# Expert weights in 16 KB packets and 2 MB transfers, with a reordered expert loop that sums in PSUM

**Profiler page.** One profiled execution on the slowest core, in us unless ns is written; L12 is line 12 of the kernel. 1 busy time (PEld: TensorE's weight loads), 2 busy tenths in 40 slices (PEclk: granted clock), 3 DMA queues, 4 the chain that ended last, 5 costly groups with the idle time before them and its releaser, 6 DMA issues.

```text
span 1163.3 us, 12986 instructions
## 1 busy us (share of the span) xinstructions
PE 1042.6 (90%) x4967; PEld 447.3 (38%) x4967; DVE 311.4 (27%) x566; ACT 163.5 (14%) x321; POOL 8.9 (1%) x21
## 2 busy tenths in 40 slices
PE   4999987899999989898989989898989898989996
PEld 4866554443434333333332324242333333333432
DVE  2366533321212121212121212020212212121214
ACT  1013332101010101010101010101010101010101
POOL 0000100000000000000000000000000000000000
PEclk9999979899999999999999999999999999989999
DMA  8667106599997999999999999999999999999992
GB/s 262 251 255 287 73 15 243 239 416 416 419 417 307 421 416 419 417 417 418 417 419 417 419 415 421 414 423 414 422 413 422 414 422 413 422 413 418 418 418 107
DMA packets 78850, 423.66 MB, mean 364 GB/s; under 512 B 8356, under 2 KB 8372, under 8 KB 45972
## 3 DMA queue, kind: packets, MB, share of 16 engines
q1 hardware_dynamic: 76788, 422.09, 89.1%
q10 hardware_dynamic: 2048, 1.39, 0.6%
HBM read 422.40 MB, written 1.05 MB: 364 GB/s over the span
## 4 chain that ended last, share of the span: by engine, by line
PE 44%; SPq 23%; DMA 22%; DVE 4%; issue 4%; ACT 2%; ACTq 1%; POOL 0%; POOLq 0%; DVEq 0%
DMA dn_ring<-in_w_down_dram 22%; PE psum L698 15%; SPq L244 14%; PE psum L712 10%; SPq L248 9%; PE psum L527 5%; PE psum L606 3%; PE psum L668 2%; PE psum L503 2%; PE psum L533 2%; PE psum L684 1%; PE psum L561 1%; PE psum L688 1%; ACT shared L482 1%; DVE shared L1025 0%
## 5 line engine op out<-in xcount | busy, mean ns | idle before, releaser
L698 PE MATMUL psum<-gu_ring,shared 128*64 128x512 f32 x2048 | 444.8, 592 | 0.0
L712 PE MATMUL psum<-dn_ring,shared 128*64 128x512 f32 x1024 | 244.8, 627 | 60.9 <-DMA dn_ring<-in_w_down_dram 44.8
L698 PEld LDWEIGHTS psum<-gu_ring,shared 128*64 128x64 f32 x2048 | 143.4, 137 | 283.3 <-issue 277.6
L1022 DVE TENSOR_SCALAR shared<-psum 128x512 f32<-128x512 f32 x32 | 22.1, 692 | 710.1 <-PE psum L698 710.1
L712 PEld LDWEIGHTS psum<-dn_ring,shared 128*64 128x64 f32 x1024 | 73.2, 143 | 211.9 <-issue 137.1
L1011 DVE TENSOR_TENSOR xres<-xres,psum 128x1024 f32<-128x1024 f32 x66 | 79.9, 1212 | 9.4 <-PE psum L684 9.4
L480 ACT ACTIVATE shared<-shared 128x512 f32<-128x512 f32 x32 | 20.1, 630 | 423.7 <-DVE shared L1022 423.7
L684 PE MATMUL psum<-shared 64*128 64x512 f32 x264 | 69.9, 628 | 0.8 <-ACT shared L475 0.8
L668 PEld LDWEIGHTS psum<-shared,hmix 128*128 128x128 f32 x544 | 64.9, 199 | 13.3 <-issue 12.1
L668 PE MATMUL psum<-shared,hmix 128*128 128x128 f32 x544 | 68.1, 286 | 1.1 <-DVE shared L968 1.1
L503 PE MATMUL psum<-ident,shared 128*128 128x128 f32 (+1 forms) x245 | 44.7, 291 | 23.0 <-DVE shared L1029 12.9
(11 more groups left out here) (141 smaller groups left out, 433.6 us busy)
## 6 DMA issues: line engine op xcount, KB each, us to landing
gu_ring<-in_w_gate_up_dram SPq DMA_DIRECT2D x256, 1024.0 KB, 20.2
dn_ring<-in_w_down_dram SPq DMA_DIRECT2D x128, 1024.0 KB, 11.5
gu_ring<-in_w_in_dram SPq DMA_DIRECT2D x12, 1024.0 KB, 20.4
dn_ring<-in_w_out_dram SPq DMA_DIRECT2D x4, 1024.0 KB, 8.2
xres<-in_x_dram SPq DMA_DIRECT2D x2, 512.0 KB, 5.2
out_dram<-hmix SPq DMA_DIRECT2D x2, 512.0 KB, 2.6
dn_ring<-in_b_gate_up_dram ACTq DMA_DIRECT2D x3, 256.0 KB, 12.6
gu_ring<-in_final_norm_w_dram SPq DMA_DIRECT2D x1, 512.0 KB, 3.9
```

The costliest lines, as they stand in the source:

```text
L698: last = mm(bank[2 + b][CAP * c:CAP * (c + 1), :], xg[:, k, CAP * half:CAP * (half + 1)], gu_ring[:, s, w0:w0 + 512], start=False, stop=(k ...
L712: last = mm(bank[4][CAP * c:CAP * (c + 1), :], actT[:, a0:a0 + CAP], dn_ring[:, q, w0:w0 + 512], start=False, stop=(k == KT - 1), skip_gro ...
```

**Timings so far.**

| | before |
|---|---|
| time, median of 3 runs | 1165.0 us (1164.08 to 1165.87) |
| span of the profiled execution | 1163.3 us |
| TensorE matmul busy | 1042.6 us (90%) |
| VectorE busy | 311.4 us (27%) |
| ScalarE busy | 163.5 us (14%) |
| HBM read | 422.40 MB, 364 GB/s over the span |
| DMA packets on the main queue | 76788, 89.1% of 16 engines' span |
| w_gate_up: transfers, size, packet | 256 of 1024 KB, 8 KB packets |
| w_down: transfers, size, packet | 128 of 1024 KB, 4 KB packets |
| chain that ended last, by engine | PE 44%, SPq 23%, DMA 22%, DVE 4% |

**Computes.**

```python
gu = xb @ w_gate_up[e] + b_gate_up[e]          # 1024 x 2048
gate, up = gu[:, :D_FF], gu[:, D_FF:]
gate = jnp.minimum(gate, SWIGLU_LIMIT)
up = jnp.clip(up, -SWIGLU_LIMIT, SWIGLU_LIMIT)
act = (up + 1.0) * (gate * jax.nn.sigmoid(SWIGLU_ALPHA * gate))
return (act @ w_down[e] + b_down[e]) * g[:, None]   # 1024 x 1024
...
x = x + sum over each token's experts
x = rms_norm(x, final_norm_w)
```

**Change tried.** Rows of the weights are dealt to partitions so that each partition reads 16 KB in one piece: two neighbouring rows of w_gate_up (row 256q + 2p + j), four neighbouring rows of w_down (row 512q + 4p + k). Each transfer is 2 MB, and a semaphore stands for each 2 MB. hmix and act_t are written with the matching permutation, and the norm weight comes in it too (ffn_p). The load order is the same in every pair but the last ones. The combine accumulates all experts in banks 0, 1, 5 and 6, and xres is added once, after the loop; the gather moves to banks 2 and 3. The biases of the next expert go before its weights' wait, the transposes of the selection behind the down projection. The +1 of up is in its bias, and the sigmoid reads the unclipped gate from PSUM and is clipped by sigmoid(ALPHA*LIMIT).

```diff
-GUN, DNN = 16, 4
+GUN, DNN = 8, 2
...
-            gu_v = w_gate_up[0, :, :, :].rearrange("e (k p) c -> p e k c", p=P)
-            dn_v = w_down[0, :, :, :].rearrange("e (k p) c -> p e k c", p=P)
...
+            gu_v = w_gate_up[0, :, :, :].rearrange("e (q p j) c -> p e q (j c)", p=P, j=2)
+            dn_v = w_down[0, :, :, :].rearrange("e (q p k) c -> p e q (k c)", p=P, k=4)
...
-            for j in range(2):
-                load_gu_half(j, 2 * j + 2, 0)
-                load_dn_second(j, 2 * j + 1)
-                load_gu_half(j, 2 * j + 2, 1)
-                load_dn_first(j, 2 * j + 2)
-            with sp.Fori(2, more * PAIRS + (PAIRS - 2)) as j:
+            with sp.Fori(0, more * PAIRS + (PAIRS - 2)) as j:
                 e = ((j + 1) % PAIRS) * 2
                 load_gu_half(j, e, 0)
                 load_dn_second(j, (j % PAIRS) * 2 + 1)
+                load_gu_half(j, e, 1)
                 load_dn_first(j, e)
-                load_gu_half(j, e, 1)
-
             j = more * PAIRS + (PAIRS - 2)
+            load_gu_half(j, NE - 2, 0)
             load_dn_second(j, NE - 3)
-            load_gu_half(j, NE - 2, 0)
+            load_gu_half(j, NE - 2, 1, (0, 1))
             load_dn_first(j, NE - 2)
-            load_gu_half(j, NE - 2, 1)
+            load_gu_half(j, NE - 2, 1, (2, 3))
             load_dn_second(more * PAIRS + (PAIRS - 1), NE - 1)
...
             def expert(j, half):
...
-                turn_sel(nth(1, 1))
-                if half == 0:
-                    pe.wait_ge(xg_ready, j + 1)
-                pe.wait_ge(bias_sel_ready, nth(1, 1))
-                for b in range(2):
-                    for c in range(2):
-                        add_bias(2 + b, c, FF * b + 512 * c)
                 gate_up(j, half)
-                pe.wait_ge(yrow_ready, nth(1, 1))
+                combine(nth(1, 1))
                 for c in range(2):
-                    add_bias(4, c, 2 * FF + 512 * c)
-                pe.wait_ge(combT_ready, nth(1, 1))
-                combine(0, 0, nth(2, 1))
-                if half == 0:
-                    combine(1, 5, nth(2, 1))
-                else:
-                    gather(j + 2)
-                    combine(1, 0, nth(2, 2))
+                    last = add_bias(4, c, 2 * FF + 512 * c, half)
+                last.then_inc(bias_used, 1)
                 pe.wait_ge(act_ready, nth(1, 1))
                 for c in range(4):
                     last = turn(bank[7][:, P * c:P * (c + 1)], act_t[:, P * c:P * (c + 1)])
                 last.then_inc(actT_done, 1)
+                if half == 0:
+                    gate_up_bias(nth(1, 2), 1)
+                else:
+                    gather(j + 2)
                 pe.wait_ge(actT_ready, nth(1, 1))
                 down(j, half)
+                turn_sel(nth(1, 1))
+                if half == 1:
+                    pe.wait_ge(xg_ready, j + 2)
+                    gate_up_bias(nth(1, 2), 0)
 
             gather(1)
+            combine(1, True).then_inc(bias_used, 1)
```

More of the change, by code:

```diff
@@ L57, in sem @@
             return ctx.enter_context(nc.semaphore(name))
-        gu_ring = sb("gu_ring", [P, GUN, WS])
-        dn_ring = sb("dn_ring", [P, DNN, WS])
+        gu_ring = sb("gu_ring", [P, 2 * GUN, WS])
+        dn_ring = sb("dn_ring", [P, 2 * DNN, WS])
         xres = sb("xres", [P, TT, D])
@@ L65, in moe_block @@
         posm = sb("posm", [P, TT, 2 + NE * ROUNDS + 2])
-        gates = sb("gates", [P, TT, 2 + NE])
+        gates = sb("gates", [P, TT, NE + 1])
         ident = sb("ident", [P, P])
@@ L70, in moe_block @@
         rb = sb("rb", [P, NE])
+        ffn_p = sb("ffn_p", [P, KT])
         st = sb("st", [P, 64])
@@ L114, in moe_block @@
         xg = part(0, 1024).rearrange("p (k n) -> p k n", k=KT)
-        gate_t = part(1024, 512)
         up_t = part(1536, 512)
@@ L123, in moe_block @@
         selg = part(4608, 256).rearrange("p (a e n) -> p a e n", a=TT, e=2)
-        bias_sel = part(4992, CAP // 2).bitcast(BF16)
-        expert_of = part(5024, NE + 1)
+        bias_sel = [part(4992 + CAP // 2 * i, CAP // 2).bitcast(BF16) for i in range(2)]
+        expert_of = part(5056, NE + 1)
         psum = ctx.enter_context(nc.psum_tensor("psum", [P, 8, 512], F32))
@@ L135, in moe_block @@
         rw_in = sem("rw_in")
+        ffn_in = sem("ffn_in")
         w_in_in = [sem(f"w_in_in{i}") for i in range(12)]
@@ L194, in moe_block @@
         dn_used = sem("dn_used")
-        gate_ready = sem("gate_ready")
         sig_ready = sem("sig_ready")
@@ L203, in moe_block @@
         yrow_ready = sem("yrow_ready")
-        comb_done = sem("comb_done")
-        comb_added = sem("comb_added")
         dve_loop = sem("dve_loop")
-        lin_ready = sem("lin_ready")
+        bias_used = sem("bias_used")
+        sig_top = sem("sig_top")
+        acc_done = sem("acc_done")
         tok = "b (a p) d -> p (b a) d"
@@ L247, in load_dn, with load_gu @@
+            dn_v = w_down[0, :, :, :].rearrange("e (q p k) c -> p e q (k c)", p=P, k=4)
+            def load_gu(e, half, q):
+                s = 4 * half + q
+                sp.dma_start(gu_ring[:, 2 * s:2 * s + 2, :].rearrange("p (e j) c -> p e (j c)", e=1),
+                             gu_v[:, bass.ds(e, 1), q, :]).then_inc(gu_in[s], 16)
             def load_dn(e, q):
-                sp.dma_start(dn_ring[:, q:q + 1, :].rearrange("p e (k c) -> p e k c", k=2),
-                             dn_v[:, bass.ds(e, 1), 2 * q:2 * q + 2, :]).then_inc(dn_in[q], 16)
+                sp.dma_start(dn_ring[:, 2 * q:2 * q + 2, :].rearrange("p (e j) c -> p e (j c)", e=1),
+                             dn_v[:, bass.ds(e, 1), q, :]).then_inc(dn_in[q], 16)
@@ L252, in _ @@
             for s in range(GUN):
-                if s < 12:
-                    sp.wait_ge(w_in_used, s + 1)
-                elif s == 12:
+                if s < 6:
+                    sp.wait_ge(w_in_used, 2 * s + 2)
+                else:
                     sp.wait_ge(w_in_used, 12)
-                elif s < 15:
                     sp.wait_ge(scores_done, 2 * NH)
-                else:
[L260 to L267, removed]
+                    if s == 7:
+                        sp.wait_ge(pv_done, 2 * NH)
@@ L268, in _, with load_gu_half @@
+                load_gu(s // 4, s // 4, s % 4)
+            sp.wait_ge(oproj_done, 4)
+            load_dn(0, 0)
+            sp.wait_ge(x1_done, TT)
+            load_dn(0, 1)
             sp.wait_ge(rounds_ready, 2)
             more = sp.value_load(more_rounds[0:1, 0:1], min_val=0, max_val=ROUNDS - 1)
[L271 to L274, removed]
+            def load_gu_half(j, e, half, chunks=range(4)):
+                for q in chunks:
+                    sp.wait_ge(gu_used, j * GUN + (4 * half + q + 1))
+                    load_gu(e + half, half, q)
@@ L448, in _ @@
             act.dma_start(rw, router_w.rearrange("o (k p) e -> p (o k) e", p=P)).then_inc(rw_in, 16)
+            act.dma_start(ffn_p[:, :].rearrange("p (q j) -> p q j", j=2),
+                          ffn_norm_w.rearrange("o (q p j) -> p (o q) j", p=P, j=2)).then_inc(ffn_in, 16)
             keep_mixT(NH - 1)
@@ L471, in _, with expert, nth @@
             n = act.value_load(rounds[0:1, 0:1], min_val=1, max_val=ROUNDS)
-            def keep_combT(v):
-                act.wait_ge(selT_done, v)
-                nc.scalar.activation(combT, bank[7][:, 0:T], ACT.Copy).then_inc(combT_ready, 1)
[L477 to L484, removed]
+            act.wait_ge(consts, 2)
+            nc.scalar.activation(st[:, 61:62], st[:, 61:62], ACT.Sigmoid, scale=ALPHA).then_inc(sig_top, 1)
+            def expert(j, half):
+                def nth(m, c):
+                    return j * (2 * m) + (m * half + c)
+                act.wait_ge(gu_used, nth(4, 4))
+                nc.scalar.activation(sig_t, bank[2][:, :], ACT.Sigmoid, scale=ALPHA).then_inc(sig_ready, 1)
+                act.wait_ge(actT_done, nth(1, 1))
+                nc.scalar.activation(actT, bank[7][:, :], ACT.Copy).then_inc(actT_ready, 1)
+                act.wait_ge(dn_used, nth(DNN, DNN))
+                nc.scalar.activation(yrow, bank[4][:, :], ACT.Copy).then_inc(yrow_ready, 1)
+                act.wait_ge(selT_done, nth(1, 1))
+                nc.scalar.activation(combT, bank[7][:, 0:T], ACT.Copy).then_inc(combT_ready, 1)
             with act.Fori(0, n) as r:
@@ L490, in _ @@
                     expert(j, 1)
-            keep_combT(n * (2 * PAIRS) + 1)
             for a in range(TT):
-                act.wait_ge(comb_added, n * (4 * PAIRS) + (a + 2))
+                act.wait_ge(x1_ready, TT + a + 1)
                 squares(a).then_inc(sq_done, 1)
@@ L656, in _ @@
             mm(bank[2][:, NE:2 * NE], tri, chosen[:, 1, :], start=False, stop=True)
-            mm(bank[3][:, 0:NE], ones, chosen[:, 0, :], start=True, stop=False)
-            mm(bank[3][:, 0:NE], ones, chosen[:, 1, :], start=False, stop=True).then_inc(pos_done, 1)
```

(130 more changed lines are left out.)

**Forecast.** The prediction took the DMA engines to bound the expert loop: 1165 - 33 (packet rate) - 8 (queue hole) + 3 (the rest) = 1127 us. It forecast 1128 us, range 1117 to 1144.

**Effect.**

| | before | after |
|---|---|---|
| time, median | 1165.2 us (1164.1 to 1165.9, 4 runs) | 1150.9 us (1144.4 to 1152.4, 4 runs) |
| span of the profiled execution | 1163.3 us | 1150.7 us |
| first w_gate_up product of the loop | 212.9 us | 220.7 us |
| first load issued in the loop | 214.7 us | 224.4 us |
| last w_down transfer has landed | about 1138 us | about 1118 us |

The account below looks back on a forecast made before the run.

Parts of the forecast that it names:

- larger packets raise their rate: Expert loop: 16 KB packets lift the DMA rate from 418 to 434 GB/s, 913 us to 880, 33 us less.
- the hole in the load queue: Third pair: two w_down loads in a row stall the queue; gate_up and down in turn give back some 8 us.
- The price of the start: Ahead of the loop: slots freed in lumps of 2 MB, a dummy combine and strided writes cost 4 us.
- TensorE's new order and the sum in PSUM lie off the path: Expert loop: a pair goes from 55.3 to about 54.5 us, transfers need 58; counts only at the end, 1 or 2 us.
- The counter-case: Expert loop: two w_down slots and 2 MB lumps run the queue dry at each expert, 1220 us; chance of slower 0.05.

**Why the prediction was wrong.**

**That the DMA engines bound the loop and that larger packets raise their rate: right, and it is the main cause.** With the packets put back to 4 and 8 KB and everything else of the change kept, transfers of 2 MB too, the kernel took 1168.5 us, against 1150.9 for the change and 1163.8 for the kernel before. The rate in the loop is 418 GB/s with the small packets and 428 to 429 with the large.

**The size of that term: a third too large, because the rate of the 8 KB packets was read too high.** The prediction drew a straight line through two packet sizes (410 GB/s at 4 KB, 426 at 8 KB) to 434 GB/s at 16 KB, and took 33 us from 381.7 MB of weights. The trace has 428.4, 611.9 ns for a packet and engine instead of 603: 381.7 MB take 891 us instead of 913, 22 us less. Two kernels that differ in packets and start the loop within 1 us of each other lie 23.9 us apart. The line itself was good. The 426 came from one window of 4 us; longer windows of the kernel before, the first while only w_down lands and the second while only w_gate_up does (us, busy of PE, PEld, DVE, ACT, POOL, PEclk, DMA share, GB/s), have

```profile
668.00:682.00 14.00, 10.79 (x50) 3.26 (x52) 0.00 (x0) 2.95 (x4) 0.00 (x0) 1.00 1.03 410
690.00:722.00 32.00, 30.44 (x149) 10.83 (x146) 7.96 (x13) 2.73 (x5) 0.00 (x0) 1.00 1.01 422
```

A packet of 8 KB at 422 GB/s takes 310.6 ns and one of 4 KB at 410 takes 159.8, so some 9 ns for each packet beside its bytes; the same line then gives 612 ns and 428 GB/s at 16 KB, which is what was measured. By these rates w_down's 130 MB give 14 us and w_gate_up's 252 MB give 9. The runs agree roughly: with w_down's packets alone back at 4 KB the kernel took 1162.6 us, 12 more than the change, and with w_gate_up's back at 8 KB too 1168.5, 6 more again, although its loop's first load was issued 5.9 us earlier (218.2 instead of 224.1 us). Without the 9 ns the line ends at 435 GB/s, by estimate. The Trainium skill, page "DMA: Bandwidth & Descriptors", section "Where 436 GB/s comes from", names a ceiling of 435.2 GB/s at the 16 SBUF ports; the windows of 60 us stay at 429 or less, and 428.4 is 98% of it, but no run here shows that the port is what holds it there. The same section has loads from HBM bound at some 358 GB/s, and the 418 and 428 measured here are above that.

**That closing the hole in the load queue gives back 8 us: wrong, the new order of loads gave nothing.** The hole closed as foreseen (429 GB/s instead of 364 from 320 to 380 us). But the order of loads put alone into the kernel before took 1163.7 against 1164.0 us, ratio 0.9998 (0.9988 to 1.0008), though its last weights landed some 9 us sooner. The prediction took the end to follow the last load at a fixed distance. It doesn't: behind the last transfer that TensorE waits for come two experts and more of its own work, 69 to 70 us in every kernel with the new order, and the whole loads of the last expert arrive inside that time. From the last load to the end it is 25 us in the kernel before, 31 with the order alone and 33 after the change. In the trace with the order alone TensorE ran some 7 us ahead of the kernel before up to the last pair but one (not counting an earlier start of the loop), and lost 5 of them in that pair, which took 60.2 us instead of 55.3 because TensorE still waited for w_down there. The new order also puts the w_down load it waits for behind 8 MB of w_gate_up. That this is the reason is argued from the order and the trace; the closed hole without it was not run.

**The price of the start: set at 4 us, measured at 10 to the first load.** The loop's first load is issued at 224.4 instead of 214.7 us. Most of it is a load that the prediction never looked at: the router's 128 KB share the DMA engines with the last w_gate_up load before the loop and with w_down, took 18.0 us to land instead of 10.7, and TensorE stood 7.8 us for them. With that load moved into attention, where the engines are idle, the changed kernel took 1144.6 us, 6.3 less than the change as made. It isn't the new small load of the norm weights behind it: with that one alone moved the time was 1151.6 us. One of four runs of the change took 1144.4 us with the load where the change has it, so the delay may not come in every execution; that run has no trace. What is left, 2.5 us to the first load (217.2 against 214.7 us with the router's weights early), fits the slots of 2 MB, of which the first comes free after two row blocks rather than one, and the longer work ahead of the loop; these were not parted.

**That TensorE's new order and the sum in PSUM lie off the path: it fits the trace, and was not tested alone.** A pair takes 54.0 us without waits instead of 55.3 (54.5 forecast), under the 58.8 that its transfers take at 428 GB/s, and VectorE does 71 us less, which shows nowhere. Order of loads, transfers of 2 MB and this reordering together cost 4.7 us when the packets are small; the order alone cost nothing, so, if the parts add, the 4.7 us belong to the transfers' size and TensorE's part together. 3.5 of them stand before the loop's first load.

**One row was misread.** The prediction had TensorE standing up to 23.2 us before a w_down transfer. The 23.23 us are that transfer's time from issue to landing. In the kernel before TensorE's longest single wait for w_down is 3.2 us (3.5 for its weight loads), and its waits make a pair 60.3 us long instead of 55.3. No term of the sum rests on it.

The sum, by kernels that ran: 1163.8, plus 4.7 for all but the packets (1168.5), minus 23.9 with large packets and the router's weights early (1144.6), plus 6.3 for these weights late (1150.9). The forecast 1128 had some 10 us too much for the rate, 8 for the hole and 6 too little for the start. So nearly all of the gain is the packets', and the late start took part of it back. The counter-case, a queue that runs dry at each expert, did not occur: the DMA share is 1.01 in every 60 us of the loop from 260 to 1100 us.

**What to carry to other kernels.**

Larger packets pay where they start small and the engines are full: here 4 KB, 8 KB and 16 KB gave 410, 422 and 428 GB/s. Read such a rate from a stretch of 10 us or more in which one kind of packet lands alone: 4 GB/s too much at 8 KB, from a window of 4 us, made the forecast gain some 10 us too large. Before a change to the bulk loads is priced, list the small loads that are in flight with them: one of 128 KB that the path waits for took back 6 of 19 us. And a hole closed in a queue is worth what the consumer's last wait moves, not what the last transfer moves; follow the time from the last awaited transfer to the end, and look at what the new order puts ahead of that transfer.

**What the runs showed of the hardware.**

The time to landing of one small load, 128 KB in pieces of 128 bytes (0.3 us by its bytes at 428 GB/s), depends on what the other queue carries at the same moment. Each row is one execution:

| w_gate_up packets and transfer | w_down packets and transfer | us to landing |
|---|---|---|
| nothing in flight | | 2.2 |
| 8 KB, 1 MB | 4 KB, 1 MB | 10.7 |
| 8 KB, 2 MB | 4 KB, 2 MB | 13.5 |
| 16 KB, 2 MB | 4 KB, 2 MB | 17.3 |
| 16 KB, 2 MB | 16 KB, 2 MB | 18.0 |

The packets of w_gate_up, of which one load goes out within 0.1 us of the router's, matter by 3.8 us, those of w_down by 0.7. Larger w_down packets had been expected to be the cause, and that was wrong. The 0.7 us may be cut short: with 16 KB in both, the bulk in flight had ended at about 200 us, before the small load landed at 200.5. The Trainium skill, page "DMA: Bandwidth & Descriptors", section "Queues, rings and completion order", says that an engine takes its queues in turn and drains a whole packet of several descriptors from one before it goes to the next. The five landings agree with queues that take turns by piece and not by byte; how many pieces one turn has, they do not settle.
